# Attention: the selected branch's scores ahead of the sliding keys' in each query tile

## The edit

Bodies go through the branches as selected, then sliding. What is done ahead of a body (`window`, now `selected`) is the block mask's transpose and the selected maxima of that tile; the sliding maxima of a tile move into the filler of its own body. The closing of the second group's maxima and its transpose stand at other places in the filler. The last steps of a tile's output follow the branch that comes last.

```diff
--- before.py
+++ after.py
@@ -708,24 +708,24 @@
     def largest(t, br, g):
         return max_jobs(t, br, g) + [("fin", t, br, g)]
 
-    def window(t):
-        a, b = largest(t, 0, 0), largest(t, 0, 1)
-        return [("Xb", t)] + a + b[:1] + [("Xm", t, 0, 0)] + b[1:] + [("Xm", t, 0, 1)]
-    seq = first(0) + norms(0) + probs(0) + [("blocks", 0)] + window(0)
+    def selected(t):
+        a, b = largest(t, 1, 0), largest(t, 1, 1)
+        return [("Xb", t)] + a + b[:1] + [("Xm", t, 1, 0)] + b[1:] + [("Xm", t, 1, 1)]
+    seq = first(0) + norms(0) + probs(0) + [("blocks", 0)] + selected(0)
     for t in range(NT):
         more = t + 1 < NT
         body = []
-        for br in range(2):
+        for br in (1, 0):
             for g in range(NKV):
                 body += score_jobs(t, br, g) + [("last", t, br, g)]
-        a, b = largest(t, 1, 0), max_jobs(t, 1, 1)
+        a, b = largest(t, 0, 0), max_jobs(t, 0, 1)
         if more:
             q, c = first(t + 1)[:4], first(t + 1)[4:]
-            filler = a[:2] + q[:2] + a[2:4] + q[2:] + a[4:] + c[:1] + b[:1] + [("Xm", t, 1, 0)] + c[1:]
-            filler += b[1:4] + norms(t + 1) + b[4:] + probs(t + 1) + [("fin", t, 1, 1), ("blocks", t + 1)]
-            filler += [("Xm", t, 1, 1)] + window(t + 1)
+            filler = a[:2] + q[:2] + a[2:4] + q[2:] + a[4:] + c[:1] + b[:1] + [("Xm", t, 0, 0)] + c[1:]
+            filler += b[1:4] + norms(t + 1) + b[4:] + [("fin", t, 0, 1)] + probs(t + 1) + [("Xm", t, 0, 1)]
+            filler += [("blocks", t + 1)] + selected(t + 1)
         else:
-            filler = a + b[:2] + [("Xm", t, 1, 0)] + b[2:] + [("fin", t, 1, 1), ("Xm", t, 1, 1)]
+            filler = a + b[:2] + [("Xm", t, 0, 0)] + b[2:] + [("fin", t, 0, 1), ("Xm", t, 0, 1)]
         seq += spread(body, filler)
 
     out, pend, later = [], [], []
@@ -739,7 +739,7 @@
                 out.append(later.pop(0)[1])
             out.append(("out", t, br, g))
             later.append([2, ("XO", t, br, g)])
-            if (br, g) == (1, 1):
+            if (br, g) == (0, 1):
                 later.append([5, ("Xo", t)])
 
     for st in seq:
@@ -1165,7 +1165,7 @@
                 elif kind == "blocks":
                     choose(t)
                 elif kind == "XO":
-                    if st[2:] == (0, 0):
+                    if st[2:] == (1, 0):
                         read(dve, ("cv", t))
                     use(st)
 
```

## The computation

```python
pc = masked_softmax(sc, (c_end[None, :] <= t[:, None]))          # compressed branch
imp = jnp.einsum('bgrqn,nj->bgqj', pc, overlap)
score = jnp.where(valid, imp + jnp.where(forced, BIG, 0.0), -BIG)
top, idx = lax.top_k(score, n_sel)                               # block choice
...
ps = masked_softmax(ss, mask)                                    # selected branch, scores only in chosen blocks
o_s = jnp.einsum('bqgrm,bqgmd->bqgrd', ps, vg)
...
pw = masked_softmax(sw, mask)                                    # sliding branch, d < 512
o_w = jnp.einsum('bgrqk,bkgd->bqgrd', pw, vb)
o = gates[..., 0:1] * o_c + gates[..., 1:2] * o_s + gates[..., 2:3] * o_w
```

## Where the time went without the edit

| what | value |
|---|---|
| median of 3 runs | 4129.35 us (4127.38 to 4130.25) |
| profiled execution, its own time | 4127.68 us |
| its span | 4126.1 us |
| TensorE (PE) matmul busy | 3805.1 us (92%) |
| VectorE (DVE) busy | 1666.0 us (40%) |
| ScalarE (ACT) busy | 921.2 us (22%) |
| mean granted TensorE clock | 0.965 |
| first and last exponential of the score chunks start | 669.5 and 1570.0 us |

### Profiler output for the unedited kernel

One profiled execution on the slowest core, in us unless ns is written; L12 is line 12 of the kernel. 1 busy time (PEld: TensorE's weight loads), 2 busy tenths in 40 slices (PEclk: granted clock), 3 DMA queues, 4 the chain that ended last, 5 costly groups with the idle time before them and its releaser, 6 DMA issues. The chain is left out here.

```text
span 4126.1 us, 46225 instructions
## 1 busy us (share of the span) xinstructions
PE 3805.1 (92%) x16522; PEld 2297.6 (56%) x16523; DVE 1666.0 (40%) x4259; ACT 921.2 (22%) x1784; POOL 422.6 (10%) x594
## 2 busy tenths in 40 slices
PE   6999987999999993899999999859999999998999
PEld 3555554555555551344444444448888888886444
DVE  1111115455556565776776776540001001001444
ACT  1111114444445551010110110101111111111332
POOL 1111123111112120000000000000000000000121
PEclk9999997999999996999999999869999999999999
DMA  3111115000000004011111111148735557665332
GB/s 138 49 46 53 47 37 214 6 11 6 11 6 11 11 11 169 19 45 52 34 44 50 33 47 37 50 177 324 277 142 202 217 201 266 227 249 225 114 114 97
DMA packets 171690, 419.80 MB, mean 102 GB/s; under 512 B 11701, under 2 KB 32185, under 8 KB 171608
## 3 DMA queue, kind: packets, MB, share of 16 engines
q1 hardware_dynamic: 138608, 309.87, 21.2%
q10 hardware_dynamic: 20200, 62.61, 3.9%
q0 software_dynamic: 12800, 46.27, 3.2%
HBM read 330.71 MB, written 88.01 MB: 101 GB/s over the span
## 5 line engine op out<-in xcount | busy, mean ns | idle before, releaser
L1450 DVE SCALAR_TENSOR_TENSOR d_conv_acc<-d_conv_in,d_conv_tapsT,d_conv_acc 128x128 f32<-128x128 f32 x2040 | 540.9, 344 | 0.0
L459 PE MATMUL a_Z<-w_proj,a_hT 128*128 128x512 f32 (+1 forms) x1280 | 505.4, 556 | 0.7 <-ACT a_hT L336 0.7
L1353 PE MATMUL d_G<-w_merge,d_hT 128*128 128x512 f32 x1024 | 448.6, 596 | 1.4 <-DMA d_hT<-hT_d 1.4
L459 PEld LDWEIGHTS a_Z<-w_proj,a_hT 128*128 128x128 f32 x1280 | 242.5, 190 | 253.0 <-issue 238.0
L1778 PEld LDWEIGHTS e_GT<-e_xT,w_gate 128*128 128x128 f32 x3008 | 344.5, 193 | 23.3 <-issue 23.3
L1778 PE MATMUL e_GT<-e_xT,w_gate 128*128 128x128 f32 x3008 | 344.9, 276 | 0.9 <-DVE e_xT L1822 0.9
L1783 PE MATMUL e_UT<-e_xT,w_up 128*128 128x128 f32 x3008 | 343.6, 275 | 0.0
L1783 PEld LDWEIGHTS e_UT<-e_xT,w_up 128*128 128x128 f32 x3008 | 339.7, 192 | 0.0
L1793 PE MATMUL e_Y<-w_down,e_hT 128*128 128x512 f32 x752 | 335.3, 599 | 0.0
L1353 PEld LDWEIGHTS d_G<-w_merge,d_hT 128*128 128x128 f32 x1024 | 193.7, 192 | 233.8 <-issue 232.4
L1059 ACT ACTIVATE b_pT_ring<-b_X 128x512 f32<-128x512 f32 x412 | 243.0, 598 | 243.3 <-PE b_X L980 200.5
(11 more groups left out here) (346 smaller groups left out, 4386.4 us busy)
## 6 DMA issues: line engine op xcount, KB each, us to landing
w_gate<-in_w_exp_gate SPq DMA_DIRECT2D x32, 2048.0 KB, 11.3
w_up<-in_w_exp_up SPq DMA_DIRECT2D x32, 2048.0 KB, 16.3
w_down<-in_w_exp_down SPq DMA_DIRECT2D x32, 2048.0 KB, 22.0
y_d<-e_y_rows ACTq DMA_DIRECT2D x47, 512.0 KB, 9.0
y_d<-zero_row SPq DMA_DIRECT2D x1, 16384.0 KB, 53.4
w_proj<-in_w_in SPq DMA_DIRECT2D x4, 2048.0 KB, 14.9
a_x_rows<-in_x SPq DMA_DIRECT2D x16, 512.0 KB
hT_d<-a_hT SPq DMA_DIRECT2D x16, 512.0 KB, 2.6
```

What stands on the lines that cost most here:

```text
L459: last = nc.tensor.matmul(Z[n][:, 0:m], hT[:, k, :], w[:, k, o:o + m], start=(k == 0), stop=(k == KD - 1))
L1353: last = nc.tensor.matmul(G[b][:, :], hT[:, k, :], K.wm[half][:, k, ts(b, HALF)], start=(k == 0), stop=(k == KD - 1))
L1450: ins = nc.vector.scalar_tensor_tensor(acc[:, k, :], src, cwT[:, k, t:t + 1], acc[:, k, :], ALU.mult, ALU.add)
```

## On the chip

New time over old: 1.0091, so slower.

The changed kernel takes 4167.56 us (median of 4 runs, 4162.09 to 4169.69), the kernel before 4129.69 us (median of 4 runs, 4127.38 to 4130.25). The ratio is 1.0091, with a 95% interval of 1.0073 to 1.0108: 37.9 us slower. The two profiled executions took 4169.69 and 4127.68 us, so the traces have to explain 42.0 us.

A forecast was written before the change was run, and what follows sets the result against it. The prediction took TensorE to bound attention, with no work added or removed. Its terms, 31 + 2 + 3 - 7 = 29 us slower, gave 4158 us, range 4134 to 4174 us.

The forecast's parts named there:

- a stand of TensorE in 15 bodies: Behind the block mask's transpose: the first selected maximum waits for ScalarE's four copies, about 2.1 us each, 31 us in all.
- one in the prologue: The same wait for ScalarE's four mask copies before the first score: 2 us more.
- the longer prologue: 32 selected maxima replace 10 sliding ones before the first score; beyond matmul work the bodies lose, 3 us are lost.
- a smoother order: Selected maxima not forced into a body's first ten chunks, small tiles carrying a smaller tile's maxima: 7 us of idle time back.
- a score chunk only rarely in its place: Behind the mask's transpose: it counts for one unit in the spreading, a chunk releases about ten, so chunks rarely come between.
- the later first score: Prologue: maxima take 21.4 us in place of 11.4; with the wait and two transposes the score comes about 14 us later.

## Review

### Why the prediction was right in direction and size, and what it missed

The forecast was 4158 us, 29 us slower, from four terms: 31 us for a stand of TensorE in 15 bodies, 2 for one in the prologue, 3 for the longer prologue, and 7 given back by a smoother order. Measured were 4167.56 us, 37.9 slower.

**The main cause, as forecast.** In each tile the first selected maximum has to wait until ScalarE has copied the transposed block mask into the query operands by four copies. Before, sliding maxima stood there, which don't read the mask. TensorE bounds attention (before, it was busy for 864.31 of 900.00 us of the bodies), so the stand is added to the time. The changed kernel's profile shows it: 34.3 us in 16 places, where the kernel before went on at once. (In four places it waited for these copies a little later, when a score chunk took the PSUM bank that they read: 3.2 us in all.) Forecast were 33. With score chunks put between the mask and the first selected maximum, by one weight in the spreading, the time fell from 4167.56 to 4137.91 us. With the same wait put alone into the kernel before, whose order stayed, it rose from 4128.77 us (the kernel before in that series of runs) to 4187.01 us.

**Each stand was read from the prologue's rows as 2.1 us, with a score chunk only rarely in its place.** Measured: 2.19 us in nine places, 2.46 to 2.59 in five where ScalarE first had another job to finish, and 0.86 in the two of fifteen bodies where a chunk came between.

**Missed: what the stand does to TensorE's clock.** The forecast charged the stand alone. Before, the granted clock was 1.00 in the bodies but for 3.4 us near their end; in the changed kernel it fell to its lower level, 1.2 of 2.4 GHz, at half of the stands, for 3.4 or 6.8 us each time, 41 us in all. Two comparisons give its price, from TensorE's busy time in the bodies. In the changed kernel with the maxima waiting for two of the four copies it was busy 13.0 us less, with 27.3 us less at the half clock. In the kernel before with the wait alone it was busy 23.1 us more, with 47.8 us more at the half clock. Both are 0.48 us for each us at the half clock. For the changed kernel, with 37.6 us more of it than before, this makes an estimated 18 us. The Trainium skill ("TensorE: Matmul & The Clock Gate", section "What's actually happening") says that a block in hardware sets the array's clock by how busy it has been of late, 1.2 GHz where idle and 2.4 GHz where busy. The traces agree: each of the eight stretches begins within 2 us of the end of a stand of 2.19 to 2.59 us. The stand that ends at 1233.5 us is one: the 10 us before it had a clock of 1.00 and TensorE busy throughout, the 10 us around it 7.41 us busy and 0.83.

**Mis-sized: the prologue.** The forecast priced the 22 maxima that leave the bodies at their mean duration of 539 ns, 12 us. With the 32 selected maxima of the first tile put into the prologue of the kernel before, the bodies became 13.4 us shorter, at most 0.42 us for each, and an estimated 0.33 without the 6.0 us less at the half clock. The duration of a matmul in the profile overlaps the next one's, and is no price: 320 times 539 ns are 172 us, where the group kept TensorE busy for 153.8. So 22 maxima are worth 7 to 9 us, and against the 13.9 us by which the first score came later the term is 5 to 7 us and not 3. That run alone, with a longer prologue still, was 11.0 us slower. The forecast's 14 us for the later first score were right in part by luck. It set 32 reductions alone, at 669 ns, against the 11.4 us that the whole stretch of the ten sliding maxima took with its closings. From the first maximum to the first score's matmul the changed kernel took 22.4 us, 11 us more and not 10: 16 reductions took 9.66 us, 0.60 each, so 32 take some 19, and the closings the rest. From the mask's transpose to the first maximum it took 2.5 us more than before, and the transpose itself came 0.8 us later.

**Mis-sized: the give-back.** Forecast were 7 us, from idle time. TensorE was without work for 35.7 us of the bodies before; in the changed kernel it is for 52.3 us, 32.1 of them in the stands, so all other idle time fell by 15.5 us. About 3.5 us of this are waits that the stand took over, as in the kernel before with the wait alone. The other 12 or so come with the order. Where chunks stood between or two copies were waited for, the idle time apart from the stands was 24.9 and 21.5 us, 10.8 and 14.2 less than before. That the selected maxima's even spread is the reason is argued only; no run changed the spread alone.

The terms now close: 13.9 us for the later first score, 32.1 for the stands in the bodies, about 18 for the clock, less 7 to 9 for the maxima that left the bodies and less 15.5 of other idle time, make 39 to 42 us, and the end of attention came 41.3 us later. So the total fitted better than its terms: the clock was left out and the prologue taken too small, and a give-back of twice the forecast size made up part of it.

### What to carry to other kernels

In an order of work that all engines follow, look at what each job behind a hand-over reads. Two jobs of the same kind and cost can differ in whether they need the last copy of another engine, and then swapping them costs its whole latency on the bounding engine, however idle the other one is. Put work that doesn't read it between, or signal the part that is needed first; here one weight in the spreading took back 29.7 of 37.9 us. And a stand on TensorE is dearer than it looks: ask what the granted clock does behind it.

### What the runs showed of the hardware

- In the changed kernel, with TensorE otherwise some 90% busy or more, eight of fourteen stands of 2.19 to 2.59 us were followed by 3.4 or 6.8 us at the half clock: all five above 2.4 us, three of the nine of 2.19 us, none before 1160 us. With stands of 2.30 to 2.74 us in the kernel before, there were 51 us at the half clock, the first at 821 us. With stands of 1.23 to 1.64 us (19.1 us in 14 places) there were 14 us, all behind 1490 us.
- A us at the half clock cost 0.48 us of TensorE's busy time in both comparisons. At 1.2 GHz of 2.4 TensorE does half its work, which would be 0.50, so hardly any of it was hidden.
- VectorE's reductions of 128x512 out of PSUM, one after the other, came every 0.60 us (16 in 9.66 us), though each is given with 0.67 to 0.69; ScalarE's copies of 0.57 us came every 0.48. The mean duration in a group is above the pace.
